# A decoder trunk with expert retrieval: U runs 20 slots ahead of V instead of 16, the weights' steps get slots of their own, and a tile's sum is added bank by bank

### What does this kernel compute?

```python
def peer(h, w_q, sub_keys, u_tab, v_tab):          # h: 512 tokens x 1024
    ...                                            # blocks of 128 tokens, 8 heads, 16 picks a head
        q = (xb @ w_q).reshape(tb, PEER_HEADS, 2, PEER_D_KEY // 2)
        s = jnp.einsum('thcd,hckd->thck', q, sub_keys, preferred_element_type=jnp.float32)
        top_s, top_i = lax.top_k(s, kk)
        ...
        expert = jnp.take_along_axis(cand_idx.reshape(tb, PEER_HEADS, kk * kk), best_pos, axis=-1)
        gate = jax.nn.softmax(best_s, axis=-1)
        u = u_tab[expert]
        act = jax.nn.gelu(jnp.einsum('td,thkd->thk', xb, u, preferred_element_type=jnp.float32),
                          approximate=False)
        w = (gate * act).astype(xb.dtype)
        return jnp.einsum('thk,thkd->td', w, v_tab[expert])

for l in range(DEPTH):
    ...                                            # x = x + mix @ w_out[l]
    h = rms_norm(x, ffn_norm_w[l])
    x = x + peer(h, peer_w_q[l], peer_sub_keys[l], peer_u[l], peer_v[l])
```

### Which lines change?

U runs 20 slots (a chunk and 4 slots) ahead of V instead of 16. The steps that make a chunk's indices and weights move from the chunk's own first slots into set slots of the chunk before: Gelu at slot 12, the weights at 13, their transpose at 14, the block product at 15. The sum of a tile is added in two halves, one for each PSUM bank: the first at slot 11 of the tile's last chunk, the second at slot 3 of the next tile's first chunk; TensorE waits for the first half at slot 0 and for the second at slot 8. The front's lead is 3 loads for each of 12 slots instead of 2 for each of 16. Gathers, rings and arithmetic are the same.

```diff
-LEAD_SLOTS = 16
-LEAD_LOAD = 2
+LAG = 4
+LEAD_SLOTS = 12
+LEAD_LOAD = 3
...
-    SPREAD_AT, FLIP_AT, INDEX_AT = 6, 8, 10
+    U_AHEAD = SLOTS + LAG
+    SPREAD_AT, FLIP_AT, INDEX_AT = 2, 4, 5
+    GELU_AT = SLOTS - LAG
+    WTS_AT, WTS_FLIP_AT, BLOCK_AT = GELU_AT + 1, GELU_AT + 2, GELU_AT + 3
+    ADD_AT = (SLOTS // 2 + 3, 3)
+    SUM_BANKS = len(ADD_AT)
...
-        def interleave(front, slot_u, slot_v, begin, index):
+        def interleave(front, slot_u, slot_v, weigh, index):
...
-            for s in range(SLOTS):
-                slot_u(0, s)
-                index(0, s)
             done = PARTS_ALONE
-            for n in range(CHUNKS * SLOTS):
+            for n in range(-U_AHEAD, CHUNKS * SLOTS):
                 c, s = divmod(n, SLOTS)
-                if c + 1 < CHUNKS:
-                    slot_u(c + 1, s)
-                begin(c, s)
-                if c + 1 < CHUNKS:
+                if n + U_AHEAD < CHUNKS * SLOTS:
+                    slot_u(*divmod(n + U_AHEAD, SLOTS))
+                if 0 <= c + 1 < CHUNKS:
                     index(c + 1, s)
+                    weigh(c + 1, s)
+                if n < 0:
+                    continue
...
         def _(pool):
...
-            for c in range(-1, CHUNKS):
...
+            for n in range(-U_AHEAD, CHUNKS * SLOTS):
+                ahead = n + U_AHEAD
+                if ahead < CHUNKS * SLOTS:
...
+                    if ahead >= U_RING:
+                        pool.wait_ge(u_used, ahead - U_RING + 1)
+                    e = head * TOPK + s
+                    gather(u_rows, u_ring, U_RING, u_landed, ahead, experts[:, tile % TILES, e:e + 1])
+                if n >= 0:
+                    c, s = divmod(n, SLOTS)
+                    if s == 0:
+                        pool.wait_ge(index_ready, c + 1)
+                    if n >= V_RING:
+                        pool.wait_ge(v_used, n - V_RING + 1)
+                    gather(v_rows, v_ring, V_RING, v_landed, n, v_index[:, c % 2, s:s + 1])
...
         def _(act):
...
-            def begin(c, s):
-                if s == 0:
+            def weigh(c, s):
+                if s == GELU_AT:
                     act.wait_ge(u_used, (c + 1) * SLOTS)
                     nc.scalar.activation(acts[:, c % 2, :], dots[:, c % 2, :], ACT.Gelu).then_inc(act_ready, 1)
...
         def _(dve):
...
-            def add_tile(tile):
-
-                dve.wait_ge(v_used, (tile + 1) * PH * SLOTS)
-                for a in range(COL_TILES):
+            def add_bank(tile, half):
+
+                last = tile * PH * SLOTS + (PH - 1) * SLOTS
+                dve.wait_ge(v_used, last + (half + 1) * SLOTS // SUM_BANKS)
+                for a in range(half * COL_TILES // SUM_BANKS, (half + 1) * COL_TILES // SUM_BANKS):
...
-            def begin(c, s):
+            def weigh(c, s):
                 tile, head = divmod(c, PH)
-                if s == 0:
-                    if c % PH == 0 and c > 0:
-                        add_tile(tile - 1)
+                if s == WTS_AT:
                     dve.wait_ge(act_ready, c + 1)
...
-                if s == 1:
+                if s == BLOCK_AT:
                     dve.wait_ge(slot_filled, 2 * c + 2)
...
+            def add_up(c, s):
+                tile, head = divmod(c, PH)
+                if head == PH - 1 and s == ADD_AT[0]:
+                    add_bank(tile, 0)
+                if head == 0 and tile > 0 and s == ADD_AT[1]:
+                    add_bank(tile - 1, 1)
...
-            interleave(front, slot_u, lambda c, s: None, begin, index)
-            add_tile(LAYERS * TILES - 1)
+            interleave(front, slot_u, add_up, weigh, index)
+            add_bank(LAYERS * TILES - 1, 1)
...
         def _(pe):
...
-            def begin(c, s):
-
-                if s == 0:
+            def weigh(c, s):
+
+                if s == WTS_FLIP_AT:
...
                 if s == 0:
                     pe.wait_ge(wts_ready, c + 1)
-                    if head == 0 and tile > 0:
-                        pe.wait_ge(peer_added, tile)
+                if s % (SLOTS // SUM_BANKS) == 0 and head == 0 and tile > 0:
+                    pe.wait_ge(peer_added, (tile - 1) * SUM_BANKS + s * SUM_BANKS // SLOTS + 1)
                 pe.wait_ge(v_landed[n % V_RING], 16 * (n // V_RING + 1))
```

More of the change, by code:

```diff
@@ L444, in _ @@
             for t in range(TILES):
-                sp.wait_ge(peer_added, (LAYERS - 1) * TILES + t + 1)
+                sp.wait_ge(peer_added, SUM_BANKS * ((LAYERS - 1) * TILES + t + 1))
                 sp.dma_start(out[0, t * P:(t + 1) * P, :], xs[:, t, :]).then_inc(stored, 16)
@@ L490, in gather @@
                 ).then_inc(landed[n % depth], 16)
-            for c in range(-1, CHUNKS):
[L493 to L507, removed]
-                        if s == 0:
[L509 to L512, removed]
+            for n in range(-U_AHEAD, CHUNKS * SLOTS):
+                ahead = n + U_AHEAD
+                if ahead < CHUNKS * SLOTS:
+                    c, s = divmod(ahead, SLOTS)
+                    tile, head = divmod(c, PH)
+                    if s == 0 and c % HPC == 0:
+                        k, part = divmod(c, HALF * PH)
+                        pool.wait_ge(routed, (k * QJ + head // HPC) * HALF + part // PH + 1)
+                    if ahead >= U_RING:
[9 more added lines that the diff above has]
+                    gather(v_rows, v_ring, V_RING, v_landed, n, v_index[:, c % 2, s:s + 1])
         @block.scalar
@@ L553, in front @@
                         else:
-                            act.wait_ge(peer_added, (l - 1) * TILES + t0 + p + 1)
+                            act.wait_ge(peer_added, SUM_BANKS * ((l - 1) * TILES + t0 + p + 1))
                         stats(t0 + p, p)
@@ L677, in finish @@
                     rsqrt_seed(slice(0, 2 * HEADS), HD)
-            def begin(c, s):
-                if s == 0:
+            def weigh(c, s):
+                if s == GELU_AT:
                     act.wait_ge(u_used, (c + 1) * SLOTS)
                     nc.scalar.activation(acts[:, c % 2, :], dots[:, c % 2, :], ACT.Gelu).then_inc(act_ready, 1)
-            interleave(front, lambda c, s: None, lambda c, s: None, begin, lambda c, s: None)
+            interleave(front, lambda c, s: None, lambda c, s: None, weigh, lambda c, s: None)
         @block.vector
@@ L1333, in slot_v @@
                 ins.then_inc(v_used, 1)
-            interleave(front, lambda c, s: None, slot_v, begin, index)
+            interleave(front, lambda c, s: None, slot_v, weigh, index)
 _NAMES = ["x", "attn_norm_w", "w_in", "diff_q_norm_w", "diff_k_norm_w", "lambda_q1", "lambda_k1", "lambda_q2",
```

### What did one profiled run look like?

One profiled execution on the slowest core, in us unless ns is written; L12 is line 12 of the kernel. 1 busy time (PEld: TensorE's weight loads), 2 busy tenths in 40 slices (PEclk: granted clock), 3 DMA queues, 4 the chain that ended last, 5 costly groups with the idle time before them and its releaser, 6 DMA issues.

```text
span 3261.4 us, 34294 instructions
## 1 busy us (share of the span) xinstructions
PE 1969.2 (60%) x12064; PEld 907.4 (28%) x12064; DVE 2252.2 (69%) x5209; ACT 444.1 (14%) x760; POOL 2211.2 (68%) x2074
## 2 busy tenths in 40 slices
PE   7775545867764554777766544487776555444444
PEld 3453211323342331233333222132333233111111
DVE  2449887469668878556857878746966898855554
ACT  2320001113110010112211001111311000000000
POOL 0016777757777777757777777775777767677775
PEclk9896566977776665787777766598877677555556
DMA  5238999999999999999999999999999999999998
GB/s 190 78 116 331 380 397 369 399 348 375 357 406 405 375 374 391 372 359 396 362 380 406 373 380 395 357 396 356 383 350 406 407 397 409 394 409 406 409 409 343
DMA packets 351472, 1185.94 MB, mean 364 GB/s; under 512 B 37666, under 2 KB 38212, under 8 KB 351044
## 3 DMA queue, kind: packets, MB, share of 16 engines
q0 software_dynamic: 294912, 1073.87, 85.1%
q1 hardware_dynamic: 56388, 109.88, 9.1%
HBM read 1181.52 MB, written 2.10 MB: 363 GB/s over the span
## 4 chain that ended last, share of the span: by engine, by line
POOL 28%; DMA 25%; PE 17%; issue 15%; DVE 13%; ACT 1%; DVEq 0%; POOLq 0%
POOL v_ring L487 14%; POOL u_ring L487 14%; DMA u_ring<-in_peer_u,experts 14%; DMA v_ring<-in_peer_v,v_index 12%; PE act_bank L1099 7%; PE peer_acc L1328 4%; DVE u_ring L1050 3%; PE dve_banks L1099 2%; DVE xs L997 2%; PE act_bank L1186 1%; DVE h L923 1%; DVE v_wts L1035 1%; PE act_bank L1083 0%; PE dve_banks L1231 0%; PE act_bank L1200 0%
## 5 line engine op out<-in xcount | busy, mean ns | idle before, releaser
L487 POOL DMA_INDIRECT u_ring<-in_peer_u,experts x1024 | 1109.5, 1083 | 566.3 <-issue 290.3
L1328 PE MATMUL peer_acc<-v_ring,v_wts 128*32 128x256 f32 x8192 | 862.7, 523 | 913.1 <-DMA v_ring<-in_peer_v,v_index 786.3
L487 POOL DMA_INDIRECT v_ring<-in_peer_v,v_index x1024 | 1096.2, 1070 | 465.8 <-issue 249.7
L1050 DVE SCALAR_TENSOR_TENSOR u_ring<-u_ring,h 128x1024 f32<-128x1024 f32 x768 | 941.3, 1226 | 551.5 <-DMA u_ring<-in_peer_u,experts 535.0
L1328 PEld LDWEIGHTS peer_acc<-v_ring,v_wts 128*32 128x32 f32 x8192 | 211.4, 128 | 1462.5 <-DMA v_ring<-in_peer_v,v_index 1163.2
L1050 DVE SCALAR_TENSOR_TENSOR u_ring<-u_ring,dve_banks 128x1024 f32<-128x1024 f32 x256 | 312.6, 1221 | 202.5 <-DMA u_ring<-in_peer_u,experts 193.7
L1099 PE MATMUL act_bank<-w_ring,hT 128*128 128x512 f32 x768 | 385.1, 652 | 20.6 <-ACT qT L530 16.8
L1186 PE MATMUL act_bank<-hT,w_ring 128*128 128x256 f32 x768 | 216.3, 444 | 0.0
L1099 PEld LDWEIGHTS act_bank<-w_ring,hT 128*128 128x128 f32 x768 | 153.2, 208 | 219.9 <-issue 211.7
L1186 PEld LDWEIGHTS act_bank<-hT,w_ring 128*128 128x128 f32 x768 | 169.8, 227 | 50.8 <-issue 20.0
L1314 PE MATMUL slot_bank<-block_of,spread 128*128 128x16 f32 x128 | 36.7, 366 | 228.4 <-DVE spread L1028 228.4
(11 more groups left out here) (170 smaller groups left out, 1851.5 us busy)
## 6 DMA issues: line engine op xcount, KB each, us to landing
w_ring<-in_w_in SPq DMA_DIRECT2D x24, 2048.0 KB
w_ring<-in_peer_w_q SPq DMA_DIRECT2D x16, 2048.0 KB
w_ring<-in_w_out SPq DMA_DIRECT2D x8, 2048.0 KB
u_ring<-in_peer_u,experts POOLq DMA_INDIRECT x1024
v_ring<-in_peer_v,v_index POOLq DMA_INDIRECT x1024
xs<-in_x SPq DMA_DIRECT2D x4, 512.0 KB, 7.1
keysT<-in_peer_sub_keys SPq DMA_DIRECT2D x2, 1024.0 KB, 16.5
out<-xs SPq DMA_DIRECT2D x4, 512.0 KB
```

The source lines that it names most:

```text
L487: pool.indirect_dma_start(ring[:, n % depth, :], None, table, bass.IndirectOffsetOnAxis(ap=rows, axis=0),).then_inc(landed[n % depth], 16)
L1050: tell(nc.vector.scalar_tensor_tensor(out=row, in0=row, scalar=1.0, in1=h, op0=ALU.mult, op1=ALU.mult, accum_out=dots[:, c % 2, s:s + 1]), ...
L1328: ins = nc.tensor.matmul(peer_acc[j * COL_TILE:(j + 1) * COL_TILE, a * V_COLS:(a + 1) * V_COLS], v_wts[:, c % 2, s, :], v_ring[:, n % V_RI ...
```

### How fast was the old version?

| what | number |
|---|---|
| time, median of 3 runs | 3268.5 us (3266.71 to 3271.97) |
| the profiled execution's own time | 3263.1 us |
| its span | 3261.4 us |
| GpSimd busy (issue of gathers) | 2211.2 us, 68% |
| VectorE busy | 2252.2 us, 69% |
| TensorE busy | 1969.2 us, 60% |
| ScalarE busy | 444.1 us, 14% |
| bytes moved | 1185.94 MB, of them 1073.87 MB by the gathers |
| mean rate | 364 GB/s |
| first U gather | 233.0 us from the span's start |
| last V gather | 3244.4 us |

### Faster or slower?

The kernel now needs 1.2% less time.

The changed kernel takes 3227.4 us, the median of 4 runs (3225.9 to 3229.6), against 3267.8 us of the kernel before in the same session: a ratio of 0.9875, 95% interval 0.9857 to 0.9892. That is 40.4 us less. The profiled execution took 3225.9 us with a span of 3224.2 us; 37.2 us of difference in the spans are to be found in the traces.

A forecast was written before the change was run, and what follows sets the result against it. The prediction took the gathers, with DMA nearly always full, as the bound. Gains of 40 us (tile ends), 20 us (chunk starts) and 3 us (tail), less 3 us (U lead) and 5 us (routing), gave about 55 us off: 3214 us, range 3165 to 3260.

The forecast's parts named there:

- Gathers bound the kernel, and only time in which DMA ran short can be won back: From 233 us on: full stretches move 406 GB/s, the mean is 364; only time GpSimd could not issue is winnable.
- nearly always full: From 233 us on, the DMA engines were said to be full nearly all the time, at 406 GB/s in full stretches.
- Tile ends: Where TensorE waits for a tile's sum: moving the halves removes this wait, five ends at 8 us, 40 us off.
- one end of 11 us: Tile end near 1450 us: two windows at 298 and 292 GB/s against 406, about 11 us missing.
- Weights' steps at the chunk's start: TensorE's 125.7 us of waits at chunk starts, covered by four slots of slack; 20 us of GpSimd's V waits won.
- The longer lead of U: Four more slots of U alone and of V alone at the ends: about 3 us lost.
- The last tile's half sum: At the kernel's tail: half of the last tile's adds leaves it, 3 us off.
- Waits for routing: Experts needed four slots earlier may lengthen the three later waits, some 18 us, by 5 us.
- The strongest way to the other side: Routing waits some 25 us longer at each of three starts, DMA limits eating the gain: about 3290 us; slower 0.10.

### Why was the prediction right, and which terms were mis-sized?

**Outcome.** Forecast was 3214 us in a range of 3165 to 3260; 3227.4 us were measured, faster as forecast and inside the range. The forecast gain was 55 us and the measured one 40 us. The range was wide, with room for gains from 8 to 103 us, so it is the terms that tell how good the forecast was.

**The main cause** is the wait for a tile's sum, which kept V buffers from coming free until the gathers ran short. With only the sum added in halves, and the U lead, the weights' steps and the front's lead as before, the kernel took 3224.2 us, 0.9866 of the time before (0.9841 to 0.9890), as much as the whole change brings (0.9875). With all the rest of the change and the sum back in one piece it took 3260.7 us, 0.9984 (0.9967 to 1.0002). There the weights' steps no longer stood between the sum and the next tile, and TensorE waited for the sum itself, 41.8 us in four waits. The split of the sum and the new places of its halves went together; a split at the old place was not run.

**Gathers bound the kernel, and only time in which DMA ran short can be won back: right.** At the tile ends near 680, 1460 and 2240 us the rate had fallen as low as 246 GB/s; at the one near 1450 us GpSimd waited 6.1, 8.5 and 4.3 us for V buffers within 24 us. With the change all six windows there are at 403 to 407 GB/s. TensorE's 125.7 us of waits for the block of weights were no such time: with the halves alone they stay (123.3 us) and the gain is still whole. That the DMA engines were "nearly always full" from 233 us on was too strong: the mean from the first gather to the last was 384 GB/s, some 160 us short of 406, and most of that lies away from the tile ends.

**Tile ends, forecast as five of 8 us, 40 us: right in sum, wrong in how it was shared out.** By the rate 42 us of transfers were missing at five tile ends. Three held 32 us of it, those where TensorE had long products of the front (5.4 to 6.6 us) on both sides of the sum. The two near 1070 and 1850 us held 10 us, with 308 and 302 GB/s in one window each, and stood at 363 and 372 after the change. That five ends at 8 us came so near the sum is in part luck: the 8 us were an estimate from one end of 11 us, and no end held about 8. One of the last ends, near 2950 us, had a wait of 6.0 us before and still moved 401 GB/s in its window, where a single wait of 5.1 us near 1840 us went with 302 GB/s; so the length of one wait does not tell whether the rate falls, and what does was not tried.

**Weights' steps at the chunk's start, forecast as 20 us: this is the term that failed.** With all of the change but the halves the kernel saved 6.6 us, by the interval between 10.8 us saved and 0.7 us lost, and at the same place in the order of gathers its trace is only 5.3 us ahead of the kernel before. It had won 18 to 28 us around three tile ends, by the count taken, where these steps had stood behind the sum, and lost 13 to 22 us elsewhere, while waits for routing grew from 17.7 to 44.9 us. That run holds the longer lead of U and the front's denser lead too; the weights' slots by themselves were not measured. In the whole change 113 us less of TensorE's waits for weights (125.7 to 13.1) stand against 220 us more of its waits for V rows (786.3 to 1006.1): TensorE was ready earlier, but the rows were not.

**The longer lead of U, forecast as 3 us at both ends: about right at V's end.** From the last U to the last V it took 35.3 us instead of 27.9, but 21 gathers instead of 17 start in that time. Counted from the same place, the 2027th of the 2048 gathers, it is 35.3 and 35.0 us in the two traces with the lead of 20 and 32.9 and 32.6 us in the two with 16, 2.4 us more. What the lead costs at U's start was not taken apart from the waits for routing there, and no run changed the lead by itself.

**The last tile's half sum, forecast as 3 us: right.** With the halves alone the time from the last U gather to the end is 3.1 us shorter (41.8 against 44.9).

**Waits for routing, forecast as 5 us more: they grew from 17.7 to 47.0 us, by 29 us.** One of them, 8.4 us long, ends at 2771.5 us and leaves a window of 273 GB/s, so the gathers ran short there. Yet taking them away brought nothing: with a front lead of 20 slots instead of 12 all but one of them were gone, the first tile became 18.6 us slower, the rest took as long as with 12 (2533.0 and 2533.6 us from the end of the first tile to the last U gather), and the kernel took 3241.4 us, 14 us more. The strongest way to the other side, a denser lead and routing waits that make the kernel slower than before (some 3290 us), did not come about; that last run shows that a longer dense lead of the front does cost time, in the first tile.

### What carries over to other kernels?

Judge a wait by whether the engine that bounds the kernel runs dry in it, window by window, and not by its total: here 113 us less of one wait brought no measurable time (125.7 to 13.1), and the waits at a few tile ends were worth the whole gain. Look for places where several pauses follow closely on each other, and take out the largest link of that chain: here the sum (6.9 us) and not the weights' steps (2.6 us). When two kernels issue the same transfers in another order, compare them at the same place of the order: with the change but the sum in one piece, the last U gather seemed 10.2 us earlier, and 5.3 us of that is left when the four gathers that had moved behind it are counted.

### What did the runs show of the hardware?

- One stream of gathers, with 6 buffers, can run as fast as two with 12. With U and V mixed, GpSimd started a gather each 1.25 to 1.29 us in the mean (2960 to 3140 us, kernel before and changed kernel) and 404 to 410 GB/s flowed. At the changed kernel's end, with V alone, the gathers from 3204 to 3210.6 us start 1.25 to 1.51 us apart, and 413 GB/s flow for a few us. What is slow is the change from two streams to one: the second to the seventh V gather behind the last U start 2.1 to 3.1 us apart, each after a wait for a V buffer, and the rate falls to 326 to 338 GB/s for 15 us:

```profile
3190.00:3195.00 5.00, 4.22 (x34) 1.31 (x34) 1.23 (x5) 0.22 (x1) 3.22 (x4) 0.50 0.93 330
...
3200.00:3205.00 5.00, 4.06 (x32) 0.80 (x32) 0.00 (x0) 0.00 (x0) 3.73 (x4) 0.50 0.98 338
3205.00:3210.00 5.00, 4.25 (x36) 0.80 (x32) 2.04 (x5) 0.00 (x0) 3.45 (x4) 0.50 1.02 413
```

- The fullest windows of 20 us in these traces move 410 to 412 GB/s at a DMA share of 1.03, so a share of 1.00 is not yet full: windows of the kernel before at 1.00 moved 373 to 390. The Trainium skill, page "DMA: Bandwidth & Descriptors", section "Anatomy of one DMA — SWDGE (gpsimd) path", has 436 GB/s as the rate beyond a fixed cost for transfers that GpSimd issues. No window read here reaches that; the highest of 20 us, 412, is 6% below it.
- In stretches such as 1240 to 1340 us of the changed kernel the rate is 316 to 352 GB/s, though in all of it GpSimd waited only 2.7 us for experts' numbers and 0.9 us for V buffers. The kernel before has such stretches too. Why the gathers run slower there was not tried and stays open.
